# RWKV pairs: where VectorE issues the next pair's second-direction streams

## The edit

In VectorE's program the six stream pieces of the second direction of pair `j + 1` are issued right behind those of the first, ahead of both calls of `steps` of pair `j`. The calls of `state` then follow one another with nothing between them. No instruction is added, removed or resized, and the other engines' programs are the same.

```diff
                 keys(j + 1)
                 for part in range(6):
                     stream(j + 1, 0, part)
+                for part in range(6):
+                    stream(j + 1, 1, part)
             steps(j, 0)
             steps(j, 1)
             for m in range(8):
                 state(j, m)
-                if after and m < 6:
-                    stream(j + 1, 1, m)
             outputs(j)
```

## The program it belongs to

```python
def wkv_scan(r, w, k, v, kk, a, s0, reverse):
    def step(s, inp):
        r_t, w_t, k_t, v_t, kk_t, a_t = inp
        sa = jnp.einsum('bhij,bhj->bhi', s, -kk_t)
        s = (s * w_t[:, :, None, :] + sa[..., None] * (kk_t * a_t)[:, :, None, :]
             + v_t[..., None] * k_t[:, :, None, :])
        return s, jnp.einsum('bhij,bhj->bhi', s, r_t)
    ...

def rwkv_mix(streams, s0, ln_w, ln_b, r_k, g_up):
    r, v, kk, per_dir, gd = streams
    (wf, kf, af), (wb, kb, ab) = per_dir
    yf, sf = wkv_scan(r, wf, kf, v, kk, af, s0[0], False)
    yb, sb = wkv_scan(r, wb, kb, v, kk, ab, s0[1], True)
    y = yf + yb
    ...
```

## Where the time went without the edit

| | us |
|---|---|
| time, median of 3 runs (lowest, highest) | 4123.64 (4104.29, 4126.84) |
| the profiled execution's own time | 4135.76 |
| its span in the trace | 4134.1 |
| TensorE matmul busy in it | 3451.0 (83%) |
| VectorE busy | 1509.9 (37%) |
| ScalarE busy | 528.1 (13%) |
| chain that ended last: TensorE, VectorE | 73%, 11% |

### Its profile

One profiled execution on the slowest core, in us unless ns is written; L12 is line 12 of the kernel. 1 busy time (PEld: TensorE's weight loads), 2 busy tenths in 40 slices (PEclk: granted clock), 3 DMA queues, 4 the chain that ended last, 5 costly groups with the idle time before them and its releaser, 6 DMA issues.

```text
span 4134.1 us, 58578 instructions
## 1 busy us (share of the span) xinstructions
PE 3451.0 (83%) x26650; PEld 2882.0 (70%) x26650; DVE 1509.9 (37%) x2070; ACT 528.1 (13%) x871; POOL 133.9 (3%) x155
## 2 busy tenths in 40 slices
PE   0198975888879858895999968888888999999997
PEld 0187865677668746784447857777777888888886
DVE  7546535630376344601324356666621000000001
ACT  1100021210100121202000034334301000000000
POOL 0000000000000000001000011121100000000000
PEclk6599987889899968997999979999999999999999
DMA  9546750224257700232336710000033444443442
GB/s 390 237 183 261 291 221 1 82 82 159 109 226 298 309 21 33 90 122 100 142 140 244 304 48 8 6 8 8 4 125 117 148 155 150 152 152 132 152 153 90
DMA packets 44969, 584.36 MB, mean 141 GB/s; under 512 B 6306, under 2 KB 6624, under 8 KB 7760
## 3 DMA queue, kind: packets, MB, share of 16 engines
q1 hardware_dynamic: 40576, 565.72, 35.8%
q0 software_dynamic: 4176, 15.35, 1.2%
HBM read 578.95 MB, written 2.10 MB: 141 GB/s over the span
## 4 chain that ended last, share of the span: by engine, by line
PE 73%; DVE 11%; DMA 8%; ACT 4%; issue 3%; POOL 0%; SPq 0%; DVEq 0%; POOLq 0%; ACTq 0%
PE PS L1172 27%; PE PS L336 18%; PE PS L1251 7%; DMA ring<-in_w_first_dram 4%; PE PS L343 3%; DVE ring L201 2%; DMA ring<-in_w_start_dram 2%; PE PS L1367 2%; PE PS L1370 2%; PE PS L1356 1%; DMA ring<-in_w_second_dram 1%; ACT W L574 1%; PE PS L473 1%; DVE W L200 1%; DVE ring L1853 1%
## 5 line engine op out<-in xcount | busy, mean ns | idle before, releaser
L1172 PE MATMUL PS<-H,ring 128*128 128x256 f32 (+2 forms) x4736 | 1155.3, 407 | 40.8 <-ACT H L1513 30.9
L1172 PEld LDWEIGHTS PS<-H,ring 128*128 128x128 f32 (+1 forms) x4736 | 901.9, 191 | 294.2 <-issue 151.4
L336 PE MATMUL PS<-H,ring 128*128 128x256 f32 x4096 | 910.1, 385 | 56.9 <-DMA ring<-in_w_first_dram 45.9
L336 PEld LDWEIGHTS PS<-H,ring 128*128 128x128 f32 x4096 | 791.6, 194 | 174.6 <-issue 58.4
L201 DVE SCALAR_TENSOR_TENSOR ring<-ring,H 128x2048 f32<-128x2048 f32 x144 | 326.2, 2288 | 135.7 <-DMA ring<-in_w_first_dram 127.6
L1251 PE MATMUL PS<-Pj,ring 128*128 128x256 f32 x1408 | 304.2, 379 | 1.2 <-DVE small L1815 1.2
L1251 PEld LDWEIGHTS PS<-Pj,ring 128*128 128x128 f32 x1408 | 267.5, 190 | 37.9 <-issue 1.6
L1809 DVE TENSOR_TENSOR Pj<-W,PS 128x512 f32 (+1 forms) x22 | 15.1, 687 | 596.1 <-PE PS L1172 596.1
L200 DVE SCALAR_TENSOR_TENSOR W<-ring,H 128x2048 f32<-128x2048 f32 x64 | 146.4, 2287 | 163.1 <-DMA ring<-in_w_first_dram 154.3
L343 PE MATMUL PS<-ring,H 128*128 128x256 f32 x768 | 167.4, 380 | 1.8 <-DMA ring<-in_w_first_dram 1.8
L1704 DVE SCALAR_TENSOR_TENSOR xT<-PS,W,xT 128x256 f32<-128x256 f32 (+1 forms) x32 | 14.7, 481 | 404.2 <-PE PS L1251 297.4
(11 more groups left out here) (399 smaller groups left out, 3174.2 us busy)
## 6 DMA issues: line engine op xcount, KB each, us to landing
ring<-in_w_first_dram SPq DMA_DIRECT2D x124, 2048.0 KB, 8.7
ring<-in_w_second_dram SPq DMA_DIRECT2D x97, 2048.0 KB, 7.7
ring<-in_w_start_dram SPq DMA_DIRECT2D x24, 2048.0 KB, 10.1
ring<-in_w_second_dram SPq DMA_DIRECT2D x32, 1408.0 KB, 6.0
H<-in_cvecs_dram POOLq DMA_DIRECT2D x3, 2048.0 KB, 15.4
Pj<-in_x_dram SPq DMA_DIRECT2D x1, 2048.0 KB, 11.2
Pj<-in_ctx_dram POOLq DMA_DIRECT2D x1, 2048.0 KB, 19.5
out_dram<-Pj SPq DMA_DIRECT2D x1, 2048.0 KB, 6.4
```

The lines of the kernel that those rows point to most:

```text
L336: last = pe.matmul(to, ring[:, slot, k, half * P:(half + 1) * P], rhs(k), start=(k == 0), stop=(k == KC - 1))
L1172: mm = pe.matmul(PS[0:cols, bank(q, half), 0:width], ring[:, q % RING].rearrange("p k n -> p (k n)")[:, k * 2 * cols + half * cols:k * 2 * ...
```

## A guess before measuring

It took a serial chain between TensorE and VectorE through `steps` and states as the bound: 2.5 us delay, less 0.5 caught up and about 0.9 from states, about 1.1 us in seven pairs, some 8 us: 4131 us, range 4112 to 4148.

## Timing with the edit

The kernel now needs 0.54% more time.

| | before | after |
|---|---|---|
| time, median of 12 runs, us (lowest, highest) | 4121.20 (4104.29, 4131.24) | 4145.49 (4123.41, 4150.06) |
| ratio after to before, 95% interval | | 1.0054, 1.0037 to 1.0071 |
| the profiled execution's own time, us | 4135.76 | 4144.81 |

The changed kernel is slower by 0.54%, and the interval lies wholly above 1. The two profiled executions differ by 9.0 us and not by the 24.3 us of the medians, because the pairs began 9.0 us earlier in the changed kernel's; inside the pairs, from the first start of line 1913 to the last `outputs`, the profile shows 584.15 us before (2449.12 to 3033.27) and 603.05 us after (2440.16 to 3043.21), 18.9 us more.

The account below looks back on a forecast made before the run.

Parts of the forecast that it names:

- Six pieces overrun the 1.48 us gap by about 2.5 us: VectorE ahead of `steps`: six pieces take 3.97 us, fill its 1.48 us idle gap and start both `steps` about 2.5 us later.
- `steps` catches up 0.5 us, since TensorE was late for reasons of its own: In `steps`: TensorE, late by itself in some pairs, uses the delay to regain 0.5 us; states begin 2.0 us later.
- The states gain about 0.9 us, since TensorE's transposes for the next pair keep part of the gain: In the states: 7.33 us could fall to 5.0, gaining 2.3; transposes keep 1.4 of it, leaving about 0.9 us.
- Net 1.1 us in each of seven pairs, 8 us, inside the band of no change: Whole kernel: about 1.1 us lost per pair with a successor, some 8 us, 4131 us, 0.2% slower; within 0.5%: 0.76.
- the one rival that it works out: Transposes hide in TensorE's waits, `steps` absorbs a further microsecond: each pair gains 1.3 us, near 4114 us; no separate chance given.
- the band called likeliest: Whole kernel's time: within 0.5% of before, given a chance of 0.76.
- Nothing after the states hides it: After the states: outputs and the next pair's scores follow from them, so nothing there can hide the loss of some 8 us.

## Review

### Why the prediction was right in its range and short of one term

The main cause of the measured 0.54% (24 us in the medians, 18.9 us in the pairs of the two profiles) is twofold. First, in each of the seven of the eight pairs of heads that have a successor, the moved pieces overrun VectorE's idle gap, so that it begins `steps`, the stage that builds the matrices from TensorE's products, 2.45 us later; at full clock (a granted clock of 1.00), shorter `steps` and states give back 1.0 us of it. Second, TensorE, which now pauses 2.7 us in the middle of `steps`, fell to half its clock at or behind the pause in six of the seven pairs: the mean clock from VectorE's first read to `outputs` was 0.78 in five of them, 0.89 in the first pair and 1.00 in the second. The low clock goes with 1.9 us in each of the five and 1.0 us in the first, against the second.

Counted directly, the stretch from line 1875 (the last work ahead of the stream pieces) to `outputs` (where VectorE reads the pair's result) took 151.6 us before and 167.6 after, summed over the seven pairs: 16.0 of the 18.9 us. Of the rest, 2.0 us lie in the last pair, where nothing was moved, and 1.1 us in the solving stages, where the chunk matrices are inverted. With five filler matmuls on TensorE in the pause, and all else as in the changed kernel, the clock was 1.00 in all seven pairs and the stretches took 157.1 us, so 10.6 of the 16.0 us came back. The other 5.5 us are less than seven times the 1.4 us that the delay costs at full clock, about 10 us, because the kernel before lost some 4 us itself in its first and seventh pairs, where its clock was 0.90 and 0.93.

- *Six pieces overrun the 1.48 us gap by about 2.5 us.* Right: VectorE's first read in `steps` came 8.61 us after line 1875 instead of 6.16.
- *`steps` catches up 0.5 us, since TensorE was late for reasons of its own.* Right at full clock: in the pair whose granted clock stayed at 1.00 it took 5.35 us, against a mean of 5.80 in pairs 1 to 5 before, and the 0.54 us that TensorE had stood idle inside its matmuls there was gone. In the five pairs at a mean clock of 0.78 `steps` took 6.77 us, so that nothing was caught up and 1.0 us more was lost.
- *The states gain about 0.9 us, since TensorE's transposes for the next pair keep part of the gain.* The mechanism was right, the size too large: 0.6 us at full clock (7.47 to 6.88 us), with the third and fifth state waiting 1.00 and 1.13 us behind the transposes; 0.1 us at the lower clock.
- *Net 1.1 us in each of seven pairs, 8 us, inside the band of no change.* This is the step that failed. At full clock the net was 1.4 us a pair; but the sum had no term for TensorE's clock, and with it the five slower pairs lost 3.3 us each against pairs 1 to 5 before. The medians moved by 24 us, three times the sum. No step of the prediction leads to a time that high, and the one rival that it works out lies on the faster side; that 4145 us still fell 3 us inside the range is in part luck. It fell outside the band called likeliest.
- *Nothing after the states hides it.* Right in five pairs: the interval from the last state to `outputs` stayed 1.62 to 1.63 us. In the first and the seventh pair it fell to that from 2.95 and 2.62 us, so 2.3 us came back there.

That the clock is a cause and not a sign: with the five fillers VectorE's first read came as late as without them (8.61 us), `steps` took 5.27 us in six of the seven pairs, the states 6.89, and the kernel took 4117.5 us against 4124.4 for the kernel before (ratio 0.9987, 0.9971 to 1.0003). That the delay starts it: the old order with only some 4 us of dead VectorE work ahead of `steps` took 4152.5 us (ratio 1.0061, 1.0038 to 1.0084), with a pause of 2.9 us on TensorE and clocks of 0.74 to 0.89. And that the new order is not itself bad: with the moved pieces cut to one column, so that they fit the gap, the kernel took 4117.7 us (0.9985, 0.9966 to 1.0004).

The Trainium skill, in "TensorE: Matmul & The Clock Gate", section "HAM oscillation — how this bites in real kernels", describes a loop whose waits put TensorE back to its low clock in every round, so that the work behind each wait starts slow. The trace agrees in kind but not in every round: in five of the seven pairs the clock was 1.00 up to the pause, 0.50 to 0.51 for some 6.7 us behind it and then 0.99, and in the second pair it stayed at 1.00.

Left open: why the second pair, with the same 2.71 us pause, stayed at full clock. Nor does the clock fall only behind so long a pause: with two of the six pieces moved, where TensorE never waited longer than 1.3 us between VectorE's first read and `outputs`, the mean clock there was 0.81 to 0.94 in four of the seven pairs. And the run with five fillers stands further below the changed kernel (28 us in the medians) than the stretches account for (10.6 us in the profiles). Part of that is the solving stages, which were 7.4 us shorter in its profile, and their length goes with the clock there: over seven pairs 349.8 us at a mean of 0.92 in the changed kernel, 348.7 at 0.94 in the kernel before, 342.4 at 0.96 with the five fillers and 340.8 at 0.96 with the one-column pieces. That last kernel has no fillers, so the shorter solving stages do not need them; whether the change itself lowers the clock there, single profiles do not tell. Two fillers put into another pause of the kernel before gave a ratio of 0.9992 (0.9974 to 1.0009), no difference that is resolved.

### What to carry to other kernels

Work moved ahead of a link between two engines delays it by what overruns the gap that the engine had there: six pieces of 4.0 us in a gap of 1.48 us came 2.45 us late, two pieces 0.1 us late, with the time at a ratio of 1.0003 (0.9985 to 1.0020). So read the gap first and move no more than fits. Then ask what the other engine does meanwhile: a longer pause of TensorE can lower its clock for the work behind it, so a sum of delays needs a clock term, read from a stretch at either level. And look at what else stands in program order between the freed steps before counting on their shortest interval.

### What the runs showed of the hardware

- A pause of 2.7 us on TensorE, with short 64x64 matmuls on both sides, was followed by some 6.7 us at half clock in five of seven pairs, by half as long in one, and by none in another with the same pause. In the kernel before, where the same place had a pause of 0.27 us in the second pair, the clock from VectorE's first read in `steps` to `outputs` was 1.00 in five of the six pairs 1 to 6. Five filler matmuls in the 2.7 us pause held it at 1.00 in all seven.
- The spread between executions of one kernel goes with the granted clock: the changed kernel's fastest run, 4123.4 us, had a mean clock of 0.912, its slowest, 4150.1 us, 0.904.
- A 128x256 float32 matmul shows as two records: at a clock of 1.00, eight of them in a row were 16 records and took 3.72 us, five were 10 records and took 2.43 us, so 0.47 to 0.49 us for each matmul.
